# Accumulation groups opened per array quarter, a wider spaced modulation and a convolution spread over 21 slots, in a two-layer hybrid decoder trunk

### What does this kernel compute?

```
for l in range(DEPTH):
    mod = silu(c) @ w_ada[l] + b_ada[l]                  # 1024 -> 6 * 1024
    sh1, sc1, gt1, sh2, sc2, gt2 = split(mod, 6)
    h = x * (1.0 + sc1) + sh1
    c_q, c_kv, k_r, conv_u, q_s, k_s, v_s = split(h @ w_in[l])
    o_mla  = mla_attention(...)        # 8 heads, causal
    o_conv = conformer_conv(...)       # GLU, depthwise conv of width 31 on 256 channels,
                                       # LayerNorm, silu, 256 x 256 product
    o_swa  = swa_attention(...)        # 4 query heads, window 128
    mix = concat([o_mla, o_conv, o_swa]) @ w_o[l]
    x = layer_norm(ALPHA * x + (1.0 + gt1) * mix, g_ln1[l], b_ln1[l])
    h = x * (1.0 + sc2) + sh2
    y = peer(h, w_pq[l], sub_keys[l], u_tab[l], v_tab[l])
    x = layer_norm(ALPHA * x + (1.0 + gt2) * y, g_ln2[l], b_ln2[l])
```

### Which lines change?

Four things change.

The modulation's 8 products all have 32 output partitions: the first on each quarter opens it, the last on each closes it, and the zero padded c goes.

```diff
-                        if kk in (0, KC - 1):
-                            e = mm(bank[:, :], cpad[:, kk // 4, :], w, start=kk == 0, stop=kk == KC - 1)
-                        else:
-                            mm(bank[q:q + QUAD, :], ccol[:, kk:kk + 1].to_broadcast([P, QUAD]), w,
-                               start=False, stop=False, tile_position=(0, q))
+                        e = mm(bank[q:q + QUAD, :], ccol[:, kk:kk + 1].to_broadcast([P, QUAD]), w,
+                               start=kk < P // QUAD, stop=kk >= KC - P // QUAD, tile_position=(0, q))
```

```diff
                 if ks[0] == 0:
                     pe.wait_ge(s["place_ready"], g + 1)
+                    if g == 0:
+                        pe.wait_ge(s["cols_out"], 1)
+                    elif g % PH == 0:
+                        pe.wait_ge(s["y_out"], g // PH)
...
-                               start=False, stop=False, tile_position=(0, lo))
+                               start=g % PH == 0 and k < P // QUAD, stop=g % PH == PH - 1 and k >= TOPK - P // QUAD,
+                               tile_position=(0, lo))
...
-                    act.wait_ge(s["y_made"], m + 1)
+                    act.wait_ge(s["v_used"], (m + 1) * PH * TOPK)
```

```diff
-DIAG_STEP = 6
+TAP_STEP = 3
+TAP_SLOT = 31.2
...
+ADA_SECOND = tuple(79.5 + 6.3 * c for c in range(8)) + (155.0, 162.0, 218, 229)
...
-        return 85 + 4.2 * c if c < 10 else (218, 229)[c - 10]
...
-                    yield ada_slot(1, k - 1) + 1
+                    yield ada_slot(1, k - 1)[0] + 0.5
...
-                                 output_weights(2, BASE[2] + 33, ("ad", 1, 9)),
+                                 output_weights(2, BASE[2] + 42, ("ad", 1, 9)),
...
+            def convolution(m, b):
+                t = m % TB
+                yield b + TAP_SLOT
+                conv = fill(("cv", m))
+                for j in range(CONV_STEPS):
+                    if j and j % TAP_STEP == 0:
+                        yield b + TAP_SLOT + j // TAP_STEP
...
+                filled(mm(conv[:, 0:CONV], zero_row, any_row[:, 0:CONV], start=False, stop=True), ("cv", m))
+                yield b + 54.2
...
+                yield b + 55.6
```

```diff
                 ada_load(0, 0)
+                ada_load(0, 1)
                 sp.dma_start(raw_b, b_ada.rearrange("l (j p) -> (l j) p", p=P)).then_inc(s["rows_in"], 16)
...
+            def first_columns():
+                yield BASE[0] + 0.9
+                pe.wait_ge(s["rows_in"], 16 * 5)
```

More of the change, by code:

```diff
@@ L480, in startup @@
                                  ).then_inc(s["rows_in"], 16)
-                for k in range(1, 4):
+                for k in range(2, 4):
                     ada_load(0, k)
@@ L775, in mixing @@
                 e.then_inc(s["exp_out"], 1)
-                yield b + 47
-                bank = full(act, ("pw", m))
-                for n in range(CC):
-                    e = f(hT[:, 4 + n, cut], bank[:, n * P:(n + 1) * P], ACT.Identity, bias=cols[:, 7 + n:8 + n])
-                e.then_inc(out_of(("pw", m)), 1)
                 for n in range(6 if t else 3):
-                    if n % 3 == 0:
-                        yield b + (51 if n else 49)
+                    if n % 2 == 0:
+                        yield b + 48.8 + 0.6 * n
                     bank = full(act, (f"pt{n}", m))
@@ L975, in mixing @@
                 half = ROPE // 2
-                def conv_statistics():
-                    yield b + 43
-                    bank = full(dve, ("cv", m))
-                    statistics(bank[:, 0:CONV], CONV, cstat, 8, s["conv_stats"])
                 if t == 0:
@@ L1084, in mixing, with convolution @@
                 statistics(xt, D, stat, 14, s["ln_stats"])
+            def convolution(m, b):
+                yield b + 52.8
+                bank = full(dve, ("cv", m))
+                statistics(bank[:, 0:CONV], CONV, cstat, 8, s["conv_stats"])
             def picks(g, part):
@@ L1417, in mixing @@
                     all_scores(range(4, 6))
-                yield b + 45
-                taken(pe, ("cv", m))
-                bank = fill(("cr", m))
-                for n in range(CC):
-                    e = tr(bank[:, n * P:(n + 1) * P], crow[:, n * P:(n + 1) * P], ident)
-                filled(e, ("cr", m))
-                yield b + 46
-                taken(pe, ("cr", m))
-                bank = fill(("pw", m))
-                for n in range(CC):
-                    for k in range(CC):
-                        e = mm(bank[:, n * P:(n + 1) * P], wpw[:, k, n * P:(n + 1) * P], hnT[:, k, :],
-                               start=k == 0, stop=k == CC - 1)
-                filled(e, ("pw", m))
                 for n in range(6 if t else 3):
-                    if n % 3 == 0:
-                        yield b + (50 if n else 48)
+                    if n % 2 == 0:
+                        yield b + 48 + 0.6 * n
                     if n == 0:
```

235 lines of the change are left out of this document (112 added, 123 removed).

### What does the profiler show before the change?

One profiled execution on the slowest core, in us unless ns is written; L12 is line 12 of the kernel. 1 busy time (PEld: TensorE's weight loads), 2 busy tenths in 40 slices (PEclk: granted clock), 3 DMA queues, 4 the chain that ended last, 5 costly groups with the idle time before them and its releaser, 6 DMA issues.

```text
span 1781.7 us, 16470 instructions
## 1 busy us (share of the span) xinstructions
PE 1289.7 (72%) x5162; PEld 560.7 (31%) x5162; DVE 1022.7 (57%) x3010; ACT 414.9 (23%) x1007; POOL 969.5 (54%) x1028
## 2 busy tenths in 40 slices
PE   6878667888667668978765668888866676666555
PEld 2454423553222223345321223354422221122111
DVE  0011676686624438667665567567676667666752
ACT  1452212641201113245130103254130011000100
POOL 0000376567533436656756566655766667767763
PEclk8988789999887988989988878988997778877888
DMA  9824899999999999999999999999999999999995
GB/s 348 330 95 158 290 406 403 406 400 393 399 401 352 379 400 404 406 408 372 399 398 402 406 405 394 405 407 335 391 408 406 404 403 401 405 406 409 410 409 224
DMA packets 218745, 667.14 MB, mean 374 GB/s; under 512 B 22724, under 2 KB 52132, under 8 KB 218660
## 3 DMA queue, kind: packets, MB, share of 16 engines
q0 software_dynamic: 147456, 536.94, 76.7%
q1 hardware_dynamic: 71204, 129.16, 19.8%
HBM read 664.97 MB, written 1.05 MB: 374 GB/s over the span
## 4 chain that ended last, share of the span: by engine, by line
DMA 41%; PE 29%; DVE 13%; POOL 7%; issue 5%; ACT 4%; SPq 0%; POOLq 0%; DVEq 0%; ACTq 0%
DMA ring<-in_v_tab,vidx 19%; DMA ring<-in_u_tab,uidx 13%; PE y L1595 9%; DMA wo<-in_w_ada 7%; DVE ring L1155 6%; POOL ring L581 4%; POOL ring L593 3%; PE m L1371 3%; PE m L1261 3%; PE qb L1544 3%; PE m L1263 2%; PE m L1307 2%; PE m L1486 1%; PE m L1381 1%; ACT rows L773 1%
## 5 line engine op out<-in xcount | busy, mean ns | idle before, releaser
L1155 DVE SCALAR_TENSOR_TENSOR ring<-ring,hp 128x1024 f32<-128x1024 f32 x512 | 617.5, 1216 | 380.5 <-DMA ring<-in_u_tab,uidx 349.1
L1595 PE MATMUL y<-ring,place 128*32 128x512 f32 x2048 | 599.9, 715 | 316.7 <-DMA ring<-in_v_tab,vidx 273.4
L581 POOL DMA_INDIRECT ring<-in_u_tab,uidx x512 | 486.5, 950 | 585.5 <-DVE ring L1155 304.5
L593 POOL DMA_INDIRECT ring<-in_v_tab,vidx x512 | 482.8, 943 | 204.7 <-issue 139.9
L1595 PEld LDWEIGHTS y<-ring,place 128*32 128x32 f32 x2048 | 121.3, 121 | 628.8 <-issue 626.0
L1544 PE MATMUL qb<-wpq,hT 128*128 128x256 f32 x512 | 139.5, 412 | 4.1 <-ACT hT L814 3.2
L1544 PEld LDWEIGHTS qb<-wpq,hT 128*128 128x128 f32 x512 | 97.7, 203 | 78.3 <-issue 67.3
L927 DVE TENSOR_TENSOR modc<-m,colT 128x4 f32<-128x4 f32 x24 | 3.9, 161 | 178.3 <-PE m L1273 178.3
L1307 PE MATMUL m<-win,hT 128*128 128x480 f32 x192 | 89.9, 614 | 2.6 <-ACT hT L654 2.6
L724 ACT ACTIVATE cdiag<-cst,wdT 128x128 f32<-128x128 f32 x248 | 77.9, 395 | 36.2 <-PE m L1371 36.1
L626 ACT COPY rowbuf<-m 128x512 f32<-128x512 f32 x24 | 14.0, 584 | 255.9 <-PE m L1261 243.8
(11 more groups left out here) (220 smaller groups left out, 1315.1 us busy)
## 6 DMA issues: line engine op xcount, KB each, us to landing
wo<-in_w_ada SPq DMA_DIRECT2D x30, 1024.0 KB, 12.7
wpq<-in_w_pq SPq DMA_DIRECT2D x28, 1024.0 KB, 17.3
win<-in_w_in SPq DMA_DIRECT2D x32, 720.0 KB, 12.3
ring<-in_w_ada SPq DMA_DIRECT2D x18, 1024.0 KB, 8.6
wo<-in_w_o SPq DMA_DIRECT2D x32, 512.0 KB, 9.7
ring<-in_u_tab,uidx POOLq DMA_INDIRECT x512, 13.3
ring<-in_v_tab,vidx POOLq DMA_INDIRECT x512, 13.3
small<-in_w_uq SPq DMA_DIRECT2D x2, 768.0 KB
```

The costliest lines, as they stand in the source:

```text
L581: nc.gpsimd.indirect_dma_start(out=ring[:, n % UR, :], out_offset=None, in_=u_flat, in_offset=bass.IndirectOffsetOnAxis(ap=uidx[:, g % 2, ...
L593: nc.gpsimd.indirect_dma_start(out=ring[:, UR + n % VR, :], out_offset=None, in_=v_flat, in_offset=bass.IndirectOffsetOnAxis(ap=vidx[:, g ...
L1155: v.scalar_tensor_tensor(ring[:, n % UR, :], ring[:, n % UR, :], 1.0, HP[:, :], ALU.mult, ALU.mult, accum_out=dots[:, g % 2, k:k + 1]).the ...
L1595: e = mm(Y[n][lo:lo + QUAD, :], place[:, g % 2, run_of(k), :], ring[:, UR + (g * TOPK + k) % VR, n * 512:(n + 1) * 512], start=False, stop ...
```

### What were the times without the change?

| what | value |
|---|---|
| time, median of 3 runs (lowest to highest) | 1786.99 us (1782.27 to 1791.14) |
| the profiled execution: its own time / its span | 1783.61 us / 1781.7 us |
| mean granted TensorE clock | 0.857 |
| TensorE busy / VectorE / ScalarE / GpSimd | 72% / 57% / 23% / 54% of the span |
| DMA | 667.14 MB, mean 374 GB/s |
| gathered rows (queue q0) | 536.94 MB |

### What happened to the run time?

Change in run time: -1.8%.

The changed kernel took 1752.38 us (median of 9 runs, 1750.63 to 1759.29), the kernel before beside it 1784.93 us (10 runs, 1780.92 to 1791.39). The ratio is 0.9824, 95% interval 0.9805 to 0.9842: 32.5 us faster. The prediction said 1756 us, 31 us faster.

The account below looks back on a forecast made before the run. TensorE bounds the start, gathers at about 400 GB/s the rest. Gains of 15 (start) + 7 (convolution in gathers) + 6 (layer 2) + 1 (boundaries) + 2 (end) = 31 us give 1756 us; range 1738 to 1777.

Parts of the forecast that it names:

- rival B: TensorE was not the start's path; ScalarE and weights not landed take back the chunks' gain: 1780 us, chance 0.09.
- Rival A: Only the start gains, 15 + 2 = 17 us, the gather phase staying short of its ceiling: 1770 us, chance 0.27.
- Part 1: Modulation chunk on four quarters: 16 instructions take about 1.95 us, so a chunk gains 2.0 us, at the least favourable 1.4.
- five chunks, 10 us: In the start, modulation chunks 5 to 9 save 2.0 us each on TensorE's path, less where something else is late.
- The input projection, 1.5 us: In the start, the projection begins about 3 us sooner but meets its sixth weight tile: 1.5 us gained, between 0 and 3.
- Part 2: Convolution over 21 slots: 3 us in the start from overlap; 7 us in the gathers, bounds 13 and minus 10.
- it waits there again: In the start, TensorE uses up the 51 taps made ahead of the exponentials and waits again at the transposes.
- rival C: In blocks 1 to 3, late taps behind the exponentials hold up v products and GpSimd: 45 us lost, 1808, chance 0.06.
- Part 3: Layer 2's modulation chunks every 6.3 slots, requested half a slot earlier: 6 us back in the gathers (0 to 9).
- the wait shrinks to a few us: With layer 2's chunks 19.5 us apart, TensorE's weight waits become small enough for the ring to cover.
- of 10.3 us lost I count 6 back: In 480 to 620 us, layer 2's modulation, wider spacing recovers 6 us of the loss (0 to 9).
- Part 4: Sums of v rows opened and closed by quarter: 1 us at block boundaries (0 to 6), 2 us at the end.

Follow-up runs that it names:

- the convolution alone: Kernel before, with only the convolution spread at three taps a slot and its tail behind the value products: 1771.83 us, ratio 0.9921.
- the spacing alone: Kernel before, with only layer 2's modulation chunks every 6.3 slots and their loads half a slot earlier: 1783.03 us, ratio 0.9985.

### Why was the prediction right, and where it was not?

**The bound.** Right. The start is TensorE's and a microsecond taken off it brings the end forward: rival B is out, since quarter modulation alone took 19.7 us off the first gather and 21.4 off the time. Rival A held 17 us in all and is out by the median, the gathers gave 9.6.

**Part 1, a chunk.** The 16 instructions take 1.92 us, the forecast 1.9 to 2.0. By the Trainium skill ("TensorE: Matmul & The Clock Gate", Part 3, What overlaps and what doesn't) it would have been 2.55. The trace disagrees: in the chunk at 85.18 us the weight loads, 0.11 us each, run inside the time of the products before them, though all share the same rows. The term "five chunks, 10 us" was too small: 12.4, since two of the five run at the lower clock in part, and there 2.8 and 3.7 us go instead of 2. The prediction had said that up to twice could be saved there and didn't put it into the sum. The row that showed it is chunk 7's in the profile before (6.10 us for 4.85). Chunk 4 gave 2.1 us, as counted (5.73 to 3.64 us).

**The input projection, 1.5 us.** Zero in the profile shown: TensorE came 3.85 us sooner (36.21) and ended at 62.17 for 62.26, held by the sixth tile (2.74 us) as the prediction's working said, and for another 1.0 by the lower clock (mean 0.83 in 50 to 60 us). What was gained in chunk 4 the q products lost again to the lower clock (5.47 us for 2.83), which put the bias row at 82.36, later than the 81.06 of before. In the luckier execution it stands at 77.73.

**Part 2.** In the start, 3 us forecast: 6.0 alone, 0.5 to 4.3 beside short chunks, and the executions tell it no better; the forecast lies inside. The step "it waits there again" is right, 4.93 us. Bias row to output projection: 55.3 us, 58 forecast, 52.3 in the better executions. In the gathers, 7 us forecast, 9.7 by undoing it; rival C, taps behind the exponentials holding up v products, did not come: block 3's dip got shallower, and its 32 gathers from the 321st take 91.5 us for 97.1. But the mark set for it, above 370 GB/s, was missed: 347.

**Part 3.** Wrong in its mechanism. The failing step is "the wait shrinks to a few us": 19.5 us of spacing, of which 5.8 slots or 18 us lie between a load's request and its use, against a load measured at 20 us was taken for enough. The median from request to landing went from 12.7 to 17.0 us. (It is 12.7 to 14.6 in the kernels with the old spacing and 14.8 to 18.5 in those with a wider one. The 18.5 of the convolution alone is of second halves only, the only ones with a recorded landing there; theirs is 17.5 in the kernel before. Why loads take longer at the wider spacing isn't shown.) Chunk 1 was not looked at: with chunk 0 brought forward by 5.5 slots, it waits 14.66 us behind the 32 us of SyncE's eleven small loads and opens the one real hole, which the spacing alone has too (15.28 us, 161 GB/s). And "of 10.3 us lost I count 6 back" took the waits for the cause of the loss. By the rate in 460 to 660 us 10.8 us were lost before (385 GB/s) and 7.9 after; 2.9 came back with the whole change; by undoing the spacing it is 1.9 in that stretch and 0.8 in all the gathers, and in the times 1.8 to 2.6, none of which is 6. Moving the small loads got 5.4 more in that stretch (402 GB/s).

**Part 4.** The end is right: 2 us forecast, 1.9 found, VectorE starts 0.11 us behind the last product. The 1 us for the boundaries can't be seen. The sums of the changed kernel are opened by four products per bank, each on its own quarter, with nothing in the place of the cleared row: TensorE has 5130 instructions for 5162, the 32 of the cleared and closing rows fewer. That the sums come out right this way agrees with what the Trainium skill says ("PSUM — Partial Sum Buffer", The four PSUM rules), which the prediction had from the page alone.

**The sum.** 15 + 7 + 6 + 1 + 2 = 31. By the profiles 15.6 in the start, 9.6 in the gathers, where 14 were forecast, and 1.9: 27.1. By the medians 32.5. Chunks (+2.4) and convolution in the gathers (+2.7) were undersized, layer 2 (-3 to -5) and boundaries (-1) oversized. That the total comes out at 31 for 32.5 is in part luck: the errors of the parts cancel, and the profiled executions are 27.1 us apart, not 32.5.

**What stays open.** Undoing the convolution costs 16.1 us in the median, its profile accounts for some 10 to 14 (9.7 in the gathers, 0.5 to 4.3 in the start). Adding it alone brings 13.5 with nothing in the gathers of its one profile, which is of the slowest execution. Executions of one kernel scatter by 3 to 16 us here, and one profile each can't divide that further.

### What carries over to other kernels?

A wait is a loss only where the resource that sets the pace goes idle: before forecasting from waits, look at the transfer rate in the same stretch, and at how much of the work comes back later. When products at a lower clock are removed from the path, price each at its own row, not at the warm one. And before spacing loads by their landing time, look at what their queue issues ahead of the first one: there, in the changed kernel, the one real hole was.

### What did the runs show of the hardware?

- Eight float32 products of 32 columns (16 matmul instructions) over four quarters, all on the same 128 rows, take 1.92 us warm, no more than the six before (12 instructions, 1.91).
- The same start, instruction for instruction on TensorE, ended at 174.6, 179.0 and 181.1 to 181.4 us. The first 4.4 us are the granted clock, in 60 to 80 us (mean 0.83 or 0.66) and again in 110 to 130. Of the other 2.1 to 2.4, 1.4 to 1.7 are a longer wait for a weight tile (2.74 to 2.98 us against 1.31).
- Eleven small loads held SyncE's queue for 32.4 us; one of 1 KB, laid out by columns over the partitions, for 6.66, while its neighbour of the same form took 0.47. Issued later, beside other transfers, the same eleven took 29.3 us (624.57 to 653.86), with some of the long ones in other places (that one then 2.37, its neighbour 2.78) and some not (`g_q` 6.6 and 6.8). That speaks in part for the queue's room rather than the single load; it was not tried apart.
- Loads of 1 MB through SyncE land after 12.7 to 18.5 us (median of a profile) beside the gathers. The Trainium skill ("DMA: Bandwidth & Descriptors", Queues, rings and completion order) has each DMA engine take turns between its queues; landing times of several times what 1 MB would need at 400 GB/s (2.6 us) agree with that.
